# The causal mask of the head stage: one VectorE product, or a ScalarE copy and a GpSimd product

### Which function is being tuned?

```python
def chunked_gated_recurrence(q, k, v, logf, s0):
    ...
    b = jnp.cumsum(logf, axis=2)
    qd = q * jnp.exp(b)
    kd = k * jnp.exp(-b)
    kt = k * jnp.exp(b[:, :, -1:] - b)
    causal = jnp.tril(jnp.ones((C, C), dtype=bool))
    att = jnp.where(causal, jnp.einsum('bnthk,bnshk->bnhts', qd, kd), 0.0)
    o_intra = jnp.einsum('bnhts,bnshv->bnthv', att, v)
    ...
    o_inter = jnp.einsum('bnthk,nbhkv->bnthv', qd, s_starts)
    return (o_intra + o_inter).reshape(B, L, H, V), s_final
```

### Which lines change?

VectorE's mask goes. ScalarE copies the scores from PSUM into the bf16 buffer, after its copy of the transposed keys and before the tanh of the next job, and signals `ac`. GpSimd then multiplies the buffer by the mask in place, ahead of its product of the next job's queries, and signals `am`. The next job's scores wait for `ac` instead of `am`.

```diff
@@ -314,7 +314,7 @@
 
         names = ["cst", "sml", "ctl", "bad", "wpl", "setup", "sct", "wpgc", "co", "mod", "modt", "modx", "cast", "xi0", "xi1", "u", "us",
                  "pf", "pq", "pg", "pv", "ktt", "att", "kv", "po", "rs", "rb",
-                 "th", "fa", "qs", "kc", "sg", "os", "vt", "sb", "s0b", "np",
+                 "ac", "th", "fa", "qs", "kc", "sg", "os", "vt", "sb", "s0b", "np",
                  "pp", "rr", "rp", "kt", "qd", "qx", "am", "st", "sa", "t1", "nv", "y", "rsc",
                  "q2", "vx", "s0p", "s0l", "s0s", "nps",
                  "z", "zc", "za", "mt", "yp", "ypa", "zs", "zsl", "zpo", "zso", "dv",
@@ -390,7 +390,7 @@
                 m.then_inc(s["ktt"], 1)
                 e.wait_ge(s["q2"], i + 1)
                 if i:
-                    e.wait_ge(s["am"], i)
+                    e.wait_ge(s["ac"], i)
                 for ti in range(nt):
                     t_ = slice(ti * 128, (ti + 1) * 128)
                     m = e.matmul(PS[3][:, t_], lhsT=KT[i % 2][:, t_], rhs=Q2[i % 2][:, t_], start=True, stop=True)
@@ -642,6 +642,13 @@
                     e.wait_ge(s["kv"], KV0[i])
                 e.activation(out=KTT[:, :nt, :], in_=pkb[:, :nt, :], func=AF.Copy).then_inc(s["kc"], 1)
 
+            def copy_scores(i):
+                nt = TILES[HJ[i][1]][1] // 128
+                e.wait_ge(s["att"], i + 1)
+                if i >= 2:
+                    e.wait_ge(s["po"], i - 1)
+                e.activation(out=AM[i % 2][:, :nt, :], in_=v3(PS[3][:, :nt * 128], nt), func=AF.Copy).then_inc(s["ac"], 1)
+
             def squares(i):
                 n = TILES[HJ[i][1]][1]
                 e.wait_ge(s["po"], i + 1)
@@ -699,6 +706,7 @@
                     e.activation(out=QS[i % 2][:, :n], in_=PS[RI[("q", i)] % NRING][:, :n], func=AF.Silu).then_inc(s["qs"], 1)
                 if 0 <= it - 1 < NJ:
                     copy_kt(it - 1)
+                    copy_scores(it - 1)
                 if i + 1 < NJ:
                     decay_f(i + 1)
                 if i < NJ:
@@ -849,16 +857,6 @@
                     seq_wait()
                     TT(x8(UT[:, :, c0:c0 + n]), x8(xs), mrow8(0), ALU.add).then_inc(s["u"], 1)
 
-            def mask(i):
-                h, t = HJ[i]
-                n = TILES[t][1]
-                nt = n // 128
-                e.wait_ge(s["att"], i + 1)
-                if i >= 2:
-                    e.wait_ge(s["po"], i - 1)
-                MK = MASKS if t == 4 else MASKP
-                TT(AM[i % 2][:, :nt, :], v3(PS[3][:, :n], nt), MK.unsqueeze(1).to_broadcast([128, nt, 128]), ALU.mult).then_inc(s["am"], 1)
-
             def decay(i):
                 h, t = HJ[i]
                 n = TILES[t][1]
@@ -996,8 +994,6 @@
                 i = it
                 if i < NJ:
                     decay(i)
-                if 0 <= it - 1 < NJ:
-                    mask(it - 1)
                 if it < 4:
                     phase1(it + 1)
                 if 0 <= it - 1 < NJ:
@@ -1192,7 +1188,17 @@
 
         @block.gpsimd
         def _(e):
+            def mask(i):
+                t = HJ[i][1]
+                nt = TILES[t][1] // 128
+                e.wait_ge(s["ac"], i + 1)
+                MK = MASKS if t == 4 else MASKP
+                e.tensor_tensor(out=AM[i % 2][:, :nt, :], in0=AM[i % 2][:, :nt, :], in1=MK.unsqueeze(1).to_broadcast([128, nt, 128]), op=ALU.mult).then_inc(s["am"], 1)
+
+            e.wait_ge(s["cst"], 16)
             for i in range(NJ):
+                if i:
+                    mask(i - 1)
                 h, t = HJ[i]
                 n = TILES[t][1]
                 nch = 16 if t == 4 else 8
@@ -1221,6 +1227,7 @@
                     e.wait_ge(s["cast"], w)
                     e.wait_ge(s[sem], v)
                     e.tensor_copy(out=wslot(w), in_=STG[stg_slot[w]]).then_inc(s["cast"], 1)
+            mask(NJ - 1)
             for m in range(40):
                 j, (c0, n) = m // 5, TILES[m % 5]
                 e.wait_ge(s["tm"], 2 * m + 2)
```

### Where does the old version spend its time?

The page is one execution under the profiler, slowest core; times in us unless marked ns, Lnnn a source line. Parts: engine busy times, 40 slices in busy tenths (PEclk is TensorE's granted clock), DMA queues, the critical chain, the costliest instruction groups (busy, mean ns, idle before and its releaser), DMA issues.

```text
span 1482.4 us, 26467 instructions; the slowest of 8 cores (1467.7 to 1482.4 us)
## 1 busy us (share of the span) xinstructions
PE 1233.4 (83%) x8920; PEld 661.7 (45%) x8920; DVE 708.4 (48%) x1473; ACT 566.0 (38%) x894; POOL 212.2 (14%) x172
## 2 busy tenths in 40 slices
PE   1457998897788674999998787799999999899993
PEld 0234655555455531444443344454444444344453
DVE  0466878888888746222221367532222221124445
ACT  4223534544454322233333455524323223423333
POOL 0113233333323200121211022200000000000000
PEclk9876878999999686999999898799999999999995
DMA  9951442443253368222124632333121202723211
GB/s 276 316 158 59 144 119 86 144 145 116 89 172 110 101 25 19 65 78 72 50 86 135 234 115 72 127 115 143 58 85 58 68 21 70 256 98 114 71 58 72
DMA packets 80227, 163.06 MB, mean 110 GB/s; under 512 B 19808, under 2 KB 42464, under 8 KB 70368
## 3 DMA queue, kind: packets, MB, share of 16 engines
q1 hardware_dynamic: 80096, 161.36, 36.3%
HBM read 134.09 MB, written 27.26 MB: 109 GB/s over the span
## 4 chain that ended last, share of the span: by engine, by line
PE 66%; DVE 13%; issue 9%; DMA 6%; ACT 4%; DVEq 1%; POOL 0%; SPq 0%; ACTq 0%; POOLq 0%
PE PS L366 49%; PE PS L613 9%; DVE arena L816 5%; DVE arena L817 5%; PE PS L500 3%; ACT arena L635 2%; DMA arena<-wada 2%; DVE arena L822 1%; DMA arena<-xT 1%; PE PS L567 1%; DMA arena<-win 1%; DMA arena<-wd 1%; DVE arena L873 1%; DMA arena<-spT 1%; PE PS L460 1%
## 5 line engine op out<-in xcount | busy, mean ns | idle before, releaser
L366 PE MATMUL PS<-arena 128*128 128x512 bf16 (+1 forms) x4320 | 877.3, 363 | 84.6 <-DVE arena L822 24.3
L366 PEld LDWEIGHTS PS<-arena 128*128 128x128 bf16 x4320 | 393.7, 101 | 506.9 <-issue 164.0
L816 DVE TENSOR_TENSOR arena<-arena,PS 128x512 bf16<-128x512 f32 (+3 forms) x230 | 174.4, 763 | 243.7 <-PE PS L366 227.1
L817 DVE SCALAR_TENSOR_TENSOR arena<-arena,PS 128x128 f32<-128x128 f32 (+1 forms) x336 | 136.7, 408 | 214.7 <-ACT arena L754 95.9
L817 DVE SCALAR_TENSOR_TENSOR arena<-PS,arena 128x512 f32<-128x512 f32 (+2 forms) x146 | 98.3, 685 | 180.9 <-PE PS L613 100.8
L613 PE MATMUL PS<-arena 128*128 128x512 bf16 (+1 forms) x880 | 176.2, 361 | 1.2 <-DVE arena L816 0.7
L783 ACT ACTIVATE arena<-PS 128x512 f32<-128x512 f32 (+1 forms) x110 | 58.4, 532 | 216.0 <-PE PS L366 216.0
L635 ACT ACTIVATE arena<-arena 128x2048 bf16<-128x2048 f32 (+2 forms) x68 | 116.9, 1728 | 39.1 <-DMA arena<-wd 11.3
L613 PEld LDWEIGHTS PS<-arena 128*128 128x128 bf16 x880 | 81.0, 103 | 81.3 <-issue 7.6
L768 ACT ACTIVATE arena<-arena 128x512 bf16<-128x512 f32 (+1 forms) x80 | 44.8, 560 | 151.3 <-DVE arena L817 129.8
L754 ACT ACTIVATE arena<-PS 128x512 f32<-128x512 f32 (+1 forms) x80 | 41.6, 532 | 150.8 <-PE PS L366 141.4
(11 more groups left out here) (70 smaller groups left out, 804.4 us busy)
## 6 DMA issues: line engine op xcount, KB each, us to landing
arena<-wada SPq DMA_DIRECT2D x24, 1024.0 KB, 7.8
arena<-wgu SPq DMA_DIRECT2D x22, 1024.0 KB, 5.9
arena<-win SPq DMA_DIRECT2D x18, 1024.0 KB, 9.6
arena<-xT SPq DMA_DIRECT2D x8, 2048.0 KB, 17.9
arena<-wd SPq DMA_DIRECT2D x16, 704.0 KB, 4.2
nhs<-arena SPq DMA_DIRECT2D x8, 1024.0 KB, 5.6
arena<-wmb SPq DMA_DIRECT2D x8, 1024.0 KB, 6.0
x1s<-arena SPq DMA_DIRECT2D x4, 2048.0 KB, 7.9
```

The lines of the kernel that those rows point to most:

```text
L366: i = e.matmul(out, lhsT=wv[:, k, col:col + 128], rhs=act[:, k, c0:c0 + n], start=k == 0, stop=k == kc - 1)
L816: TT = lambda out, in0, in1, op: e.tensor_tensor(out=out, in0=in0, in1=in1, op=op)
L817: STT = lambda out, in0, sc, in1, op0, op1: e.scalar_tensor_tensor(out=out, in0=in0, scalar=sc, in1=in1, op0=op0, op1=op1)
```

### How long did it take before?

| | before |
|---|---|
| time, median of 3 runs | 1492.97 us (1490.47 to 1647.1) |
| profiled execution: time, span of the slowest core | 1483.98 us, 1482.4 us |
| busy: TensorE, VectorE, ScalarE, GpSimd | 83%, 48%, 38%, 14% |
| VectorE, 350 to 400 us | 43.66 of 50 us |
| TensorE, 350 to 400 us | 40.75 of 50 us |

### What happened to the run time?

The edit cost 1.2% of the run time.

The changed kernel takes 1507.95 us in the median (1504.59 to 1616.43), and its ratio to the kernel before is 1.0118, with a 95% interval of 1.0093 to 1.0143: slower, by about 18 us. The executions above 1600 us, here and before, are slow ones (here one die's TensorE clock was 0.83 to 0.86, the other's 0.92) and are left out of the ratio.

A forecast was written before the change was run, and what follows sets the result against it. It took VectorE as the head stage's tightest engine, with TensorE bounding some jobs: 24 us off VectorE, three jobs in five passing it on, 24 x 0.6 = 14 us; 1493 - 14 = 1479 us, range 1461 to 1496.

The forecast's parts named there:

- ScalarE takes the copy in its slack: Head stage, after the scores: the 0.597 us copy fits ScalarE's wait for TensorE before its next tanh, 1.25 us each.
- GpSimd goes to about 35% busy and the later query product hurts nobody: Head stage: GpSimd, 17 of 50 us busy, gains a 1.23 us product; its decay product starts up to 1.2 us later.
- VectorE is rid of 24 us, and three jobs in five pass it on: 14 us: Head stage: masks of thirty-two full jobs (21.9 us) and eight sample jobs (2.2) leave VectorE; 24 x 0.6 = 14 us gained.
- The strongest way to the other side: forty more GpSimd passes stretch VectorE's operations, 1501 us: Head stage: VectorE's operations beside GpSimd stretch 0.9 us a job over 0.68 saved; forty times 0.2 gives 1501 us.

### Why was the prediction wrong?

It forecast 1479 us, a gain of 14 us; the kernel became 18 us slower, beyond the upper bound of 1496 us. The main cause is GpSimd's mask product itself: with it left out (the scores then go unmasked) and all else of the change kept, the kernel took 1485.3 us, a ratio of 1.0002 to before, and with it 1.0118. It hurts by meeting VectorE. The product runs while VectorE makes the job's queries and keys, two fused products that read SBUF alone, and only one of the two engines goes on: these products took 0.93 us each instead of 0.70, 1.9 us in a head. The small operations of the reciprocal root, on 17 columns in SBUF, lost another 0.55 us a head to it; together 2.4 us in each of eight heads, 19 us.

Point by point:

- *ScalarE takes the copy in its slack.* Right. A copy of the same size at the same place, added to the kernel before, gave 1.0011, with an interval (0.9987 to 1.0035) that holds 1.
- *GpSimd goes to about 35% busy and the later query product hurts nobody.* The load was a slip in the sum: 17 of 50 us is 34% before any product is added, and 1.23 us more in a job of some 10.5 us makes about 46%. Measured were 45 and 49% (22.8 and 24.5 us of 50), the product taking 1.49 us. The later query product was harmless, as forecast: the matmuls of the scores, which wait for it, have no idle time before them. The detour of the scores was harmless too: the pass added to the kernel before as extra work, with no score going through it, cost 1.46% with its copy, no less than the whole change. But the product was priced by its own engine alone, at zero for VectorE. This is the step that failed first.
- *VectorE is rid of 24 us, and three jobs in five pass it on: 14 us.* This failed too, and independently. With VectorE's mask gone and no product in its place the gain was nothing. The count was too high: in only two jobs of five, those of the third and fourth tile, does VectorE have next to no idle time (0.2 us a job). And there the mask's 0.68 us a job was used up. From one job's first scan to the next they took 10.38 and 9.84 us before, 10.36 and 9.86 without the mask and the pass (worked out from the traces, mean of eight cores, heads 3 to 7). The reciprocal root stands in these two jobs. With the mask gone its small operations moved forward by 0.4 us, into GpSimd's query product, and grew by 1.2 us a head (4.95 to 6.16), nearly the 1.37 us of the two masks. The mask had been shielding them: it reads PSUM, and ran beside that product unhindered. In the other jobs the time became idle time of VectorE. The second tile's job took 8.78 us without the mask and 8.78 with it (the kernel before with only a ScalarE copy added), VectorE's idle time there growing from 0.9 to 1.35 us. In the sample job VectorE's wait for the states' products grew from 2.3 to 2.9 us between the same two kernels, as the prediction had said. With the small operations moved behind GpSimd's work as well, the kernel without mask and pass took 1470.0 us, a ratio of 0.9916. What the same move gives with the mask kept was not run, so how much of this is the mask's time stays open.
- *The strongest way to the other side: forty more GpSimd passes stretch VectorE's operations, 1501 us.* The mechanism was this one; its terms were not. It put the stretching at 0.9 us a job and the saving at 0.68, 8 us in all over forty jobs. The pass cost 0.5 us a job (20 us in the kernel that keeps the mask), and the mask saved nothing, so the net was 18 us. That 1501 us lies near the measured time is luck. It had been set aside though the trace of before showed the stretching plainly: an operation on 17 columns that took 1.54 us beside a GpSimd cast and ended with it, and 0.17 us alone.

The Trainium skill states the mechanism: its page "SBUF — State Buffer", section "SBUF: two separate sides", says that VectorE and GpSimd share one pair of SBUF ports, that a VectorE operation with two SBUF inputs or in a two-port mode and a GpSimd operation exclude each other for a whole instruction, and that whichever starts first goes first. The traces agree: a 0.17 us operation took 1.66 us and ended 0.03 us after GpSimd's, a mask product that came second took 2.10 us, and state updates with one input in PSUM kept 0.33 to 0.35 us. The Trainium skill's page "Perfetto Trace Analysis", section "Optimizing Scalar/DVE Operations", warns that moving work from VectorE to GpSimd might not help for this reason. The pass added alone, 20 us, bears it out.

### What carries over to other kernels?

Before work goes from VectorE to GpSimd, look in the timeline at what VectorE runs at that moment. Here operations with two inputs in SBUF, and the scalar ones on 17 columns, waited for the end of GpSimd's instruction; those that read PSUM did not. A PSUM-reading operation of VectorE beside a GpSimd pass is a good neighbour, and taking it away can put a bad one in its place. Here a reordering of VectorE's own small operations, two behind each of the last three state updates of a job instead of one behind each of its eight, gave 0.86%, about 13 us, in the kernel without mask and pass, and moving the pass behind the query product chose another victim (ratio 1.0113 instead of 1.0118).

### What did the runs show of the hardware?

- The exclusion is by whole instructions, and small operations pay most: on 17 columns 1.66 us instead of 0.16 beside a cast of 1.89 us, ten times its own length. All 1086 that started inside a GpSimd operation ended 0.03 to 0.04 us after it.
- It holds the scan too: beside GpSimd's product on 2048 columns (3.64 us) a scan of 512 took 2.65 us, and 1.22 us alone. And an operation with a single SBUF input, the scalar form on 17 columns, is held as the ones with two are. The reciprocal on 8 columns, also with one SBUF input, showed no such wait: 293 inside GpSimd products took 0.17 to 0.18 us each.
- GpSimd's mask product, 1.16 us a full tile where it stood behind the query product, beside VectorE's state updates (which read PSUM) and the small operations, took 1.49 us in the mean where it met the fused products: both sides lose.
